# A hybrid decoder layer: memory keys and values moved into the opening, gate rows read from DRAM, and two mixers' PE order changed

### What does this kernel compute?

```
proj = rmsnorm(x, g_mix) @ w_in                       # q, k, v, x/B/C, two gates z, beta, alpha, dt
g    = -exp(A_log) * softplus(alpha_raw + dt_bias)    # log decay per token and head (24 heads in all)
gc   = cumsum(g) within a chunk
decay[i, j] = exp(gc[i] - gc[j]) for j <= i           # both mixers
# 8 heads, gated delta rule: (I + lower) uw = rhs, lower = (beta k k^T) * decay, then a scan over chunks
o = rmsnorm(o) * silu(z_dn)
# 16 heads in 8 pairs, state space: y = (C B^T * decay) xd + C h exp(cumsum) , h = h * decay + B^T xd
y = rmsnorm((y + D * xs) * silu(z_ssm))
x = x + concat(o, y) @ w_out
mk, mv = split(rmsnorm(mem, g_mem) @ w_mkv)           # 256 memory rows; outputs of the layer too
x = x + softmax((rmsnorm(x) @ w_xq) mk^T) mv @ w_xo
x = x + peer_ffn(rmsnorm(x))                          # not touched
```

### What was edited?

Four edits:

- **Memory in the opening.** One phase, `opening`, takes the place of the loads, `rmsnorm`, `gates` and, later, `memory_kv`. ACT squares each tile of x when it lands. The memory is normalised there, and its keys (eight tiles, `mem_keys`, 64 fp32 products of 256 columns) and values (`mem_values`, 32 fp32 products of 512 columns) are made there. Keys and values are stored twice, as outputs and in DRAM, and are loaded again during `w_xq`.
- **Gate rows through DRAM.** `opening` turns the running sums and beta of the gate table into rows (four turns) and stores them in `gate_rows`. Each head and each pair loads its rows with a transfer whose source is broadcast over the partitions, in runs of 512 bytes: `erow` and, as a guest, `LT` in `delta_net`, `erow` for both heads of a pair in `ssd`. The row products are gone, DVE reads the rows in SBUF, and ACT takes their exponential in place.
- **Pair reordered.** PE projects x first, into B; the gate's parts go to banks 3, 7 and 3. DVE makes the differences and `D` times `CB` ahead of the convolution, and the turns no longer wait for the differences.
- **Gate's third part in `delta_net`** is projected after the turns, ahead of the inverse; the first two stay.

The new opening, on PE, after the sums and spreads of both norms:

```
+                for j in range(3):
+                    mem_keys(j)
+                pe.wait_ge(normed.sem, normed.at(KT))
+                pe.wait_ge(small_loaded.sem, small_loaded.at(len(names)))
...
+                mem_keys(3)
...
+                for j in range(4, 6):
+                    mem_keys(j)
+                pe.wait_ge(vec.sem, vector_at["decays"])
...
+                for j in range(6, KT):
+                    mem_keys(j)
+                for i, (q, a, b) in enumerate(row_parts):
+                    mm = nc.tensor.transpose(bank[3][0:G * (b - a), P * i:P * i + P], tab[:, q, a:b, :].rearrange("p c g -> p (c g)"), ident[:, :])
+                for k in range(KT):
+                    mem_values(k)
```

The new opening, on DVE:

```
...
+                for k in range(KT):
+                    nc.vector.scalar_tensor_tensor(mn[:, k, :], mn[:, k, :], mem_gain[:, k:k + 1], bank[4][:, 0:MEM], ALU.mult, ALU.mult).then_inc(mnormed.sem, 1)
+                v.wait_ge(spread.sem, 1)
+                for k in range(KT):
+                    for c, (a, n) in enumerate(CHUNKS):
+                        op = nc.vector.scalar_tensor_tensor(xn[:, k, a:a + n], x[:, k, a:a + n], gain[:, k:k + 1],
+                                                            bank[1 + c][:, 0:n], ALU.mult, ALU.mult)
+                    op.then_inc(normed.sem, 1)
```

`delta_net`, on SP and then on PE:

```
+                def load_rows(h):
+                    sp.dma_start(per_row(erow), decay_rows[bass.ds(h, 1)].to_broadcast([P, NC, P])).then_inc(rows_loaded.sem, 16)
+                    sp.dma_start(per_row(LT), beta_rows[bass.ds(h, 1)].to_broadcast([P, NC, P])).then_inc(rows_loaded.sem, 16)
...
                     sp.dma_start(out["dn_s"][bass.ds(h, 1)].rearrange("a p b n -> (a p) b n"), S1[:, :, :]).then_inc(sample_stored.sem, 16)
                     if not last:
+                        load_rows(h + 1)
                         sp.wait_ge(o_ready.sem, o_ready.at(3, h))
                         load_sample(h + 1)
```

```
-                    project(2, 0)
-                    pe.wait_ge(cur_ready.sem, cur_ready.at(1, h))
+                    for c in range(3):
+                        project(2, c)
+
                     pe.wait_ge(evacuated.sem, evacuated.at(6, h))
-                    rows(0, A, const["tri"])
-                    project(2, 1)
-                    project(2, 2)
-
-                    pe.wait_ge(diff_ready.sem, diff_ready.at(1, h))
-                    pe.wait_ge(erow_ready.sem, erow_ready.at(1, h))
                     project(3, 0)
-                    pe.wait_ge(evacuated.sem, evacuated.at(9, h))
-                    rows(4, B, None)
...
                     project(3, 1)
-                    project(3, 2)
...
                         mm.then_inc(turned.sem, 1)
 
+                    project(3, 2)
                     pe.wait_ge(v_turned_used.sem, v_turned_used.at(1, h))
```

`ssd`, on SP, on ACT, on DVE ahead of the convolution, and on PE:

```
                     sp.dma_start(row(out["ssm_s"], u), S1[:, :, :]).then_inc(state_stored.sem, 16)
                     if not last:
+                        sp.wait_ge(cdec_ready.sem, cdec_ready.at(1, u))
+                        load_rows(u + 1)
 ```

```
+                        for e in range(2):
                             act.wait_ge(diff_ready.sem, diff_ready.at(e + 1, u))
                             nc.scalar.activation(D[:, e, :], D[:, e, :], ACT.Exp).then_inc(dexp.sem, 1)
+                            nc.scalar.activation(erow[:, e, :], erow[:, e, :], ACT.Exp).then_inc(erow_ready.sem, 1)
+                        act.wait_ge(projected.sem, projected.at(1, u))
+                        evacuate(B, cb[:, 0, :], evacuated)
 ```

```
+                        v.wait_ge(rows_loaded.sem, rows_loaded.at(2, u))
+                        for e in range(2):
+                            for c in range(NC):
+                                op = nc.vector.tensor_scalar(D[:, e, CK * c:CK * c + CK], erow[:, e, CK * c:CK * c + CK],
+                                                             cur[:, 1, c, e:e + 1], 0.0, ALU.subtract, ALU.min)
+                            op.then_inc(diff_ready.sem, 1)
...
+                        v.wait_ge(dexp.sem, dexp.at(2, u))
+                        nc.vector.tensor_tensor(D[:, :, :], D[:, :, :], CB[:, None, :].to_broadcast([P, 2, TP]), ALU.mult).then_inc(m_ready.sem, 1)
                         v.wait_ge(evacuated.sem, evacuated.at(1, u))
                         conv(0, sm, then, conv_done)
```

`trunk`:

```
-            memory_kv(nc, bank, const, d, out, mkT, mv)
...
-                linear(nc, bank, "w_xq", cn, d["w_xq"], KT, KT, T, "store", qx)
+                linear(nc, bank, "w_xq", cn, d["w_xq"], KT, KT, T, "store", qx,
+                       prefetch=[(mkT[:, :, :], kept_k, mem_loaded), (mv[:, :, :], kept_v, mem_loaded)])
```

More of the change, by code:

```diff
@@ new lines, in opening @@
+        msquared, madded, msummed, mmean_ready, mroot_ready, mrstd_ready, mspread, mnormed = (
+            signal(f"mem_{n}") for n in ("squared", "added", "summed", "mean_ready", "root_ready", "rstd_ready", "spread", "normed"))
+        k_product, k_taken, v_step, v_product, v_taken = (signal(n) for n in ("k_product", "k_taken", "v_step", "v_product", "v_taken"))
+        mem_stored = signal("mem_stored", 1, 16)
+        row_parts = ((1, 0, 5), (1, 5, NC), (4, 0, 5), (4, 5, NC))
+        row_sb = sb("rows", [P, len(row_parts), P])
@@ new lines, in opening @@
+        tab_turned, rows_taken, rows_stored = signal("table_turned"), signal("rows_taken"), signal("rows_stored", 1, 16)
+        product, heads_ready, projected, cumulated = (signal(n) for n in ("product", "heads_ready", "projected", "cumulated"))
+        vec, sca = Steps(nc, ctx, "open_vector_steps"), Steps(nc, ctx, "open_scalar_steps")
+        vector_at, scalar_at = {"neg": 4, "u": 5, "decays": 14, "sums": 15, "left": 16, "whole": 17}, {"sigmoid": 1, "exp": 3, "ln": 4, "decayed": 6}
+        V_BANKS = [bank[4 + n] for n in range(4)]
@@ L262, in _ @@
             def _(sp_):
-                sp_.dma_start(bias[:, :], d["gate_bias"].partition_broadcast(P)).then_inc(loaded.sem, 16)
-                sp_.dma_start(rate[:, :], d["gate_rate"].partition_broadcast(P)).then_inc(loaded.sem, 16)
+                early = ("ident", "ones", "gains")
+                for n in early:
+                    sp_.dma_start(const[n][:, :] if len(const[n].shape) == 2 else const[n][:, :, :], d[n]).then_inc(consts_loaded.sem, 16)
+                for k in range(KT):
+                    sp_.dma_start(x[:, k, :], d["xT"][k]).then_inc(x_loaded[k].sem, 16)
@@ new lines, in _ @@
+                sp_.dma_start(mn[:, :, :], d["memT"]).then_inc(mem_loaded.sem, 16)
+                sp_.dma_start(ws[:, :, :], d["w_small"]).then_inc(small_loaded.sem, 16)
+                for n in names:
+                    if n not in early:
+                        sp_.dma_start(const[n][:, :] if len(const[n].shape) == 2 else const[n][:, :, :], d[n]).then_inc(small_loaded.sem, 16)
+                sp_.dma_start(bias[:, :], d["gate_bias"].partition_broadcast(P)).then_inc(small_loaded.sem, 16)
@@ new lines, in mem_values @@
+                def mem_values(k):
+                    pe.wait_ge(wv_loaded[k % STREAM].sem, wv_loaded[k % STREAM].at(k // STREAM + 1))
+                    if k == 0:
+                        pe.wait_ge(k_taken.sem, k_taken.at(KT))
+                    for m in range(MT):
+                        for half in range(2):
+                            mm = nc.tensor.matmul(V_BANKS[2 * m + half][:, :], mn[:, k, P * m:P * m + P], wv[:, k % STREAM, 512 * half:512 * half + 512],
+                                                  start=(k == 0), stop=(k == KT - 1))
+                    mm.then_inc((v_product if k == KT - 1 else v_step).sem, 1)
@@ new lines, in _ @@
+                pe.wait_ge(consts_loaded.sem, consts_loaded.at(3))
+                pe.wait_ge(added.sem, added.at(KT - 1))
+                pe.wait_ge(zeroed.sem, 1)
+                for t in range(NC):
+                    mm = nc.tensor.matmul(bank[0][:, t:t + 1], sq[:, 0, P * t:P * t + P], ones[:, 0:1], start=True, stop=True)
+                mm.then_inc(summed.sem, 1)
+                pe.wait_ge(madded.sem, madded.at(KT - 1))
+                for t in range(MT):
+                    mm = nc.tensor.matmul(bank[5][:, t:t + 1], msq[:, 0, P * t:P * t + P], ones[:, 0:1], start=True, stop=True)
```

312 lines of the change are left out of this document (181 added, 131 removed).

### What does the profiler show before the change?

One profiled execution on the slowest core, in us unless ns is written; L12 is line 12 of the kernel. 1 busy time (PEld: TensorE's weight loads), 2 busy tenths in 40 slices (PEclk: granted clock), 3 DMA queues, 4 the chain that ended last, 5 costly groups with the idle time before them and its releaser, 6 DMA issues. The chain is left out here.

```text
span 5560.0 us, 74104 instructions
## 1 busy us (share of the span) xinstructions
PE 4641.3 (83%) x27445; PEld 4159.4 (75%) x27445; DVE 3208.7 (58%) x6548; ACT 1561.0 (28%) x2965; POOL 1726.7 (31%) x999
## 2 busy tenths in 40 slices
PE   4999999978887675867963675999999999999996
PEld 3777777765554674847963564999999999999996
DVE  2444444435555112122139996777877777787787
ACT  1333333312222102111000453333333333333332
POOL 0111111111111222112200444555555555555552
PEclk8999999989998887988976887999999999999998
DMA  1000000001110311320310435888878888888885
GB/s 67 29 28 28 28 28 28 28 28 35 41 41 31 134 68 61 126 89 20 123 58 23 136 108 143 295 294 291 293 280 290 280 292 283 291 293 281 295 297 192
DMA packets 299969, 802.58 MB, mean 144 GB/s; under 512 B 43584, under 2 KB 188992, under 8 KB 245696
## 3 DMA queue, kind: packets, MB, share of 16 engines
q0 software_dynamic: 55296, 402.68, 20.5%
q1 hardware_dynamic: 207552, 350.36, 18.1%
q10 hardware_dynamic: 36864, 46.15, 2.6%
HBM read 709.22 MB, written 89.89 MB: 144 GB/s over the span
## 5 line engine op out<-in xcount | busy, mean ns | idle before, releaser
L126 PE MATMUL psum_banks<-f_dense_hi,exp_u_hi 128*128 128x352 f32 x2048 | 668.1, 326 | 77.9 <-POOL exp_u_lo L2236 54.0
L2245 POOL DMA_INDIRECT residual<-in_peer_rows,pick_index x384 | 509.8, 1328 | 576.4 <-DVE psum_banks L2454 510.0
L2442 DVE CUSTOM_DVE_ANT_0 residual<-residual,f_rows 128x1024 f32<-128x1024 f32 x384 | 660.9, 1721 | 40.4 <-DMA residual<-in_peer_rows,pick_index 39.5
L126 PE MATMUL psum_banks<-exp_hidden_hi,exp_v_hi 128*128 128x352 f32 x2048 | 660.6, 323 | 8.2 <-issue 6.8
L127 PE MATMUL psum_banks<-f_dense_lo,exp_u_hi 128*128 128x352 f32 x2048 | 664.2, 324 | 0.0
L128 PE MATMUL psum_banks<-f_dense_hi,exp_u_lo 128*128 128x352 f32 x2048 | 663.9, 324 | 0.0
L127 PE MATMUL psum_banks<-exp_hidden_lo,exp_v_hi 128*128 128x352 f32 x2048 | 659.4, 322 | 0.0
L128 PE MATMUL psum_banks<-exp_hidden_hi,exp_v_lo 128*128 128x352 f32 x2048 | 659.4, 322 | 0.0
L480 PE MATMUL psum_banks<-x_normed,dn_weights 128*128 128x384 f32 (+1 forms) x1536 | 526.3, 486 | 13.8 <-DMA dn_conv_w<-in_dn_conv_w 13.8
L2454 DVE SCALAR_TENSOR_TENSOR psum_banks<-residual,exp_coefs,psum_banks 128x1024 f32<-128x1024 f32 x381 | 487.6, 1280 | 0.0
L126 PEld LDWEIGHTS psum_banks<-f_dense_hi,exp_u_hi 128*128 128x128 f32 x2048 | 389.2, 190 | 87.4 <-issue 32.7
(11 more groups left out here) (480 smaller groups left out, 8981.4 us busy)
## 6 DMA issues: line engine op xcount, KB each, us to landing
exp_stage<-in_peer_u SPq DMA_DIRECT2D x128, 512.0 KB, 4.9
exp_stage<-in_peer_v SPq DMA_DIRECT2D x128, 512.0 KB, 3.8
exp_gates<-expert_gates ACTq DMA_DIRECT2D x256, 176.0 KB, 4.5
expert_gates<-route_gates SPq DMA_DIRECT2D x5, 8192.0 KB, 31.5
dn_weights<-in_w_dn SPq DMA_DIRECT2D x8, 2048.0 KB, 7.3
retrieval_q<-w_pq_stage SPq DMA_DIRECT2D x16, 576.0 KB, 2.8
residual<-retrieval_q SPq DMA_DIRECT2D x9, 1024.0 KB, 6.2
heads<-mixed_heads SPq DMA_DIRECT2D x16, 544.0 KB, 9.3
```

The costliest lines, as they stand in the source:

```text
L126: nc.tensor.matmul(out, w[0], x[0], start=start, stop=False)
L2245: nc.gpsimd.indirect_dma_start(slot[:, n % SLOTS, :, :].rearrange("p x n -> p (x n)"), None, d["peer_rows"], bass.IndirectOffsetOnAxis(ap= ...
L2442: nc.vector.tensor_tensor_reduce(u, u, xg[:, g, :], 1.0, 0.0, ALU.mult, ALU.add, dots[:, r:r + 1]).then_inc(dotted.sem, 1)
```

### How fast was the old version?

| | |
|---|---|
| median of 3 runs | 5543.38 us (5538.36 to 5554.91) |
| the profiled execution | 5561.77 us, its span 5560.0 us |
| PE busy | 4641.3 us (83%) |
| DVE busy | 3208.7 us (58%) |
| granted TensorE clock, mean | 0.914 |
| DMA | 802.58 MB, mean 144 GB/s |

### Did it help?

The kernel now needs 3.2% less time.

The changed kernel takes 5369.95 us (median of 4 runs, 5363.28 to 5374.69), the kernel before 5543.93 us in the same session (4 runs, 5538.36 to 5554.91). The ratio is 0.9683, with a 95% interval of 0.9664 to 0.9702. The forecast was 5336 us, range 5290 to 5405: the time lies in it, 34 us above the point. The profiled execution has a span of 5372.9 us, 187.1 less than that of before; 13 of these are there because the profiled execution of before lay 18 us above its median and this one 5.

A forecast was written before the change was run, and what follows sets the result against it. PE was taken to set the pace in `delta_net`, with waits for DVE's differences in `ssd` and chains in the opening and memory stage. Terms -60 - 74 - 73 = -207 us from 5543.4 gave 5336 us, range 5290 to 5405.

The forecast's parts named there:

- Memory and opening: Opening and memory stage: the 100.7 us stage goes, the opening grows by 41 us; together -60 us (-50 to -67).
- The guess that half of tiles 4 to 7 hide: Opening: of these key tiles' 14 us on PE, 7 us lie hidden around the gate table's chain.
- Heads: `delta_net`: row products and PE's wait ahead of the inverse go, 9.3 us a head, eight heads; -74 us (-50 to -80).
- The term for the moved gate part: `delta_net`: gate part 3 fills the wait ahead of the inverse, saving 3.9 us, plus 1.3 for the clock, a head.
- Pairs: `ssd`: six pairs 8 us shorter each, the first of each group 12.5 more; -73 us (-45 to -95).
- I take 9, nearer to the lower: Inner `ssd` pairs: both rows land 9 us after the start of x's projection, between bounds of 5.8 and 14.4.
- the upper bound of 14.4: Inner `ssd` pairs: latest row landing in us, if store and rows (1.6 MB) each took the 512 KB transfer's rate in turn.
- rival 1: Row transfers are slow, landing after 20 us and not 9; six pairs 11 us longer each, 5402 us; chance 0.13.
- the sign named for it: Row transfers: the forecast is wrong if they land after more than 15 us.
- rival 3: `ssd` pairs: rows land at 6 us, a pair takes 43 us, near PE's floor; 5318 us; chance 0.2.
- The fit of the Trainium skill: Row transfers in `ssd`: 2.0 us and 436 GB/s, store and rows there at 6.6 us, pairs 14 us better.

The follow-up runs named there:

- e11: Changed kernel with key tiles 4 to 7 moved behind the turns of the gate table in the opening; 5385.25 us (one run).
- e8: Changed kernel with the gate's third part in the delta mixer put back ahead of the spreads of the norms; 5434.91 us (4 runs).
- e7: Changed kernel with POOL starting the two multiplications of Cdec only when DVE's convolution is done; 5349.88 us (4 runs).
- e1: Changed kernel with the rows head by head in DRAM, one run of 4.6 KB a partition, source still shared; 5308.61 us (4 runs).
- e2: Changed kernel with each partition reading its own nine runs of 512 bytes in the state space mixer (outputs not the reference's); 5294.41 us (one run).
- e3: Changed kernel with a separate row buffer in the state space mixer, so the next pair's rows are issued a pair ahead; 5296.8 us (4 runs).
- e5: Changed kernel with rows head by head, each 512 bytes followed by 128 unused, chunks 640 bytes apart, source shared; 5308.06 us (one run).
- e9: Changed kernel with an unused 25th row behind each 24, so a head's chunks lie 12,800 bytes apart; 5309.64 us (one run).
- e6: Changed kernel with the rows stored twice in DRAM, each half of the partitions reading its own copy in the state space mixer; 5370.11 us (one run).

### Why was the prediction right, and where it was not?

The time lies in the range, but not because each term was right: the pairs and the heads both came outside their own bounds (-29.0 for -45 to -95, and -88.3 for -50 to -80), and the heads' surplus paid for part of the pairs' shortfall. That much is luck.

**Memory and opening, -60 forecast, -62.3 measured.** The stage went whole, and nothing is seen of the reload: the products of `w_xq` run over 96 us, as before. The opening grew by 38.4, not 41. By the two timelines the gate products begin 7.3 us earlier (6 forecast, 9 - 12 - 3); they take 2.0 us less, as the clock is 1.00 over them, a term that the prediction did not have; from their end to the end of the values the opening is 38.0 us longer (38.4 forecast); and the end takes 9.7 (9 forecast). So the 2.6 us are the first two of these. The guess that half of tiles 4 to 7 hide was low: in e11 the opening ends 9.3 us later, for 7; but tiles 6 and 7 take 2.8 us longer behind the gate sums than 4 and 5 ahead of them, and the two nearly cancel.

**Heads, -74 forecast, -88.3 measured.** The mechanism held in each point: row products gone, wait gone, rows hidden (DVE asked for them 27.8 us after their issue in the head above, 25 forecast, and they land in 11.5 and 16.2 us in this stage), DVE's slack not used up. The size was off in one place. The term for the moved gate part was 3.9 + 1.3 = 5.2 us a head; e8 measures 7.9. The part was priced at the rate of full clock, 4.35 us, but it stood in the stretch with the clock at 0.50: with the part back, 22.5 us lie from the sums to the products and not 16.6, so it cost 5.9 us there, and it takes 4.5 in its new place, where the wait of 3.9 was. Behind it, in the heads that were read, the inverse's first level takes 2.0 us less, and the products ahead of the sample states 1.5 less, as they run at a clock of 1.00 and not of 0.54 to 0.57; not every head has all of this (8.8 us together), hence 7.9 in the mean. The row products are then, by subtraction and not by a run of their own, the other 25 us, 3.1 a head where the term had 4.1. One reading was off as well: the 136.9 us of a head hold the 2 us from the first to the last product of the earlier trace rows, spread over seven heads, and a slip of 0.1; the period was 136.5.

**Pairs, -73 forecast, -29.0 measured.** This is the step that failed. "I take 9, nearer to the lower, since 2 MB land in 7.3": the rows are there 18.3 us after the start of the projection of x, beyond the upper bound of 14.4 too. This was nearly the condition of rival 1 (20 us), and counted from the pair's start, as the 9 was, the sign named for it (over 15 us) is what the trace shows, though one transfer has a median of 13.4. The sum of the inner pair shown, the slowest, with the measured terms: 46 + 9.3 for the rows, - 2.7, as the chain from rows to turns took 18.1 us and not 20.8 (POOL's multiplications take 2.6 us each when undisturbed, as e7 shows, and the 3.6 of the prediction had part of the taking of turns in it already), + 2.3 for the low clock behind PE's wait, which did not go: 54.9 us, as measured; the mean of the six is 52.9. In e1 the differences begin 7.8 us after the pair, PE's floor rules, and the pair is 41.8 us, which is rival 3 with its 43: all 12 us a pair are gained there, and e2, e3, e5 and e9 agree in that.

The bounds failed because they took the rate of a transfer with the same runs but with a source of its own for each partition. The prediction looked at the size of the runs and at the broadcast; neither of them alone makes the landing long (5.8 to 6.6 us in e1, e2 and e5, all near each other). What costs is the broadcast together with nine runs that lie 12,288 bytes apart. The fit of the Trainium skill in "DMA: Bandwidth & Descriptors" stands in the section "Anatomy of one DMA — SWDGE (gpsimd) path", not in "Bandwidth" as the prediction has it, and is for transfers that GpSimd issues, where here SP does. It gave, as an estimate, 5.9 us for store and rows, landing at 6.6; e1, with 7.8, comes near it, the changed kernel, with 18.3, does not. Closest to what was found is what the same page of the Trainium skill has in its section "Latency and other measured facts": copies whose rows lie 4 MB apart run at half the rate (103 GB/s, against 207 at 512 KB), 4 KB added restore it, and aliasing of channels is called an inference. The runs here show a like effect at a pitch of 12 KB, only with a shared source, and 512 bytes added are enough. That the requests meet at one part of the memory is an inference which no view here shows, so the mechanism stays open; nor was another distance that is a multiple of 4 KB tried with a shared source, save for the second copy in e6.

**POOL and DVE.** The Trainium skill's rule in "SBUF — State Buffer", section "Who interferes with whom", held, the trace agrees, and e7 shows its price, 3.8 us on DVE. The second of the two instructions is a `tensor_scalar` with one SBUF input, and was held up as well (3.14 us for 0.79); the same section counts `tensor_scalar` among those that can take both ports, and no view here shows whether it did. All this counts only while the rows are late: in e3 the same two multiplications cost the pair nothing.

### What carries over to other kernels?

When the last wait of a stage is removed, write down what its new chain begins with, and measure that one thing first: here a small transfer of a shape that no row of the trace had decided 44 us. A table in DRAM that all partitions read gets a layout in which one reader's pieces are contiguous; where they cannot be, a few hundred bytes of padding are worth a try (640 and 12,800 bytes were fast here, 12,288 slow, and no more were tried). And it gets a buffer of its own, so that its transfer is issued a turn ahead. A filler moved into a wait is worth what it costs where it stood, at the clock of that place, less what it overruns the wait, plus what the clock gives back behind it.

### What was new about the hardware?

- A broadcast transfer of 576 KB lands in 13.4 us when its nine runs of 512 bytes lie 12,288 bytes apart, in 6.1 at 12,800, 6.3 at 640, and 6.3 at 12,288 with a source of its own for each partition. The reason is open.
- Issuing suffers with it: the 512 KB load behind the rows holds SP for 6.0 us in the changed kernel and 0.3 us in e1, and lands after 15.6 us (median), where it took 6.5 in e1 and 4.0 in the kernel before:

```profile
1381.24 6.02 SPq L1201 DMA_DIRECT2D ssd_sample_in<-in_ssm_s  x1
```
```profile
1358.10 0.34 SPq L1202 DMA_DIRECT2D ssd_sample_in<-in_ssm_s  x1
```

- PE's waits cost more than their length. In the pair shown of the changed kernel a wait of 10.3 us is followed by 5 us at a clock of 0.50 and by a gate part that takes 6.18 us and not 4.47.
- The output projection and the rest, which no edit but the reload touches, differ by 7.5 us between the two profiled executions. That is not explained here, and is under half of the distance that the profiled execution of before had from its median.
